# A 16-step transformer block on eight cores: its first half pipelined anew

## The edit

- The weights: only the u weights (and `Wax`) are cast before step 0; k comes in step 0, v and q in step 1, g in step 2. The 33 casts of feed-forward weights are dealt anew: 7 of them behind the load of `w_out` (4 before), and the last 15 are issued one at a time in AC(8) and GU(8), each behind a named matmul group; before, the last 11 were issued together in AC(8).
- VectorE's order in a step: `dve_bx` of the step before comes after the first two convolutions, and its four scans stand between the convolutions and products of this step. Nothing of them is left at the step's end.
- The tanh of the input gate goes to an SBUF tile `gate_i` instead of back into its PSUM bank, and TensorE's next gate matmuls wait for that tanh, not for VectorE's product.
- ScalarE: the first `act_ucb` comes ahead of the first square of the next tile, `act_ucb` runs two channels ahead.
- TensorE does three k groups ahead of the first gate. The first residual loads of tile 8 no longer wait for the samples' `xn2` and tile 9's sum of squares.
- The V stores move from SyncE's queue to GpSimd's, the V loads of tiles 5 to 7 behind the first half. The decode samples' cache pieces get four buffers instead of three.

```diff
 EARLY_AT = {g: i for i, g in enumerate(EARLY)}
-FCAST = [(0, 4), (4, 11), (11, 22), (22, 27), (27, 33)]
-FCASTS = {2: (0, 3), 3: (3, 6), 4: (6, 8), 5: (8, 10), 6: (10, 12), 7: (12, 14), 8: (14, 18), 9: (18, 22), 10: (22, 33)}
+FCAST = [(0, 4), (4, 11), (11, 18), (18, 22), (22, 27), (27, 33)]
+FCASTS = {0: (0, 1), 1: (1, 2), 2: (2, 4), 4: (4, 5), 5: (5, 6), 6: (6, 7), 7: (7, 8), 8: (8, 11), 9: (11, 18)}
 
...
         halo_t = view(mem_q, 0, [128, 4, SUB])
-        kpc = [view(mem_q, 8192 + 4096 * i, [128, 2, 512], BF16) for i in range(2)] + [Kr[:, 0:2, 3, :]]
-        vpc = [view(mem_q, 8192 + 4096 * i + 2048, [128, 2, 512], BF16) for i in range(2)] + [Kr[:, 2:4, 3, :]]
+        gate_i = view(mem_q, 8192, [128, 4, SUB])
+        kpc = [view(mem_kv, 20480 + 4096 * i, [128, 2, 512], BF16) for i in range(4)]
+        vpc = [view(mem_kv, 20480 + 4096 * i + 2048, [128, 2, 512], BF16) for i in range(4)]
 
...
             elif d == 0:
-                sp.wait_ge(*pe_x.at(9, 3))
                 sp.wait_ge(*pe_proj.at(8, "g", 3))
-                sp.wait_ge(*dve_smp.at("xn2"))
             sp.dma_start(out=xres[d % 4], in_=xs[n, :, d, :]).then_inc(*xres_in[d % 4].on(n, d))
...
                         sp.dma_start(out=wi_s[a:a + 4].rearrange("a p k d -> p a k d"), in_=wres[:, a:a + 4, :, :]).then_inc(*wi_out.on(kind))
-                if n == 3:
+                if n == 5:
                     sp.wait_ge(*dve_smp.at("kf"))
...
                     sp.dma_start(out=o_lrus[:, :], in_=s_lst).then_inc(*smp_out.on("late"))
-                if n >= 4:
-                    for j in range(4):
-                        sp_vstore(sp, n, j)
-                    if n < 8:
-                        sp_vload(sp, n)
+                    sp_vload(sp, 4)
             sp_x(sp, 9, 0)
             sp_x(sp, 9, 1)
-            sp_vload(sp, 8)
+            for n in (5, 6, 7):
+                sp_vload(sp, n)
             sp_x(sp, 9, 2)
             sp_x(sp, 9, 3)
+            sp_vload(sp, 8)
             for n in range(8, LAST + 1):
...
             if c > 0:
-                pe.wait_ge(*dve_gates.at(n, "w", c - 1))
+                pe.wait_ge(*(act_gates.at(n, "i", c - 1) if n <= 8 else dve_gates.at(n, "w", c - 1)))
             elif 0 < n <= 8:
-                pe.wait_ge(*dve_gates.at(n - 1, "w", 3))
+                pe.wait_ge(*act_gates.at(n - 1, "i", 3))
             elif n == 0:
...
         def pe_step(pe, n):
-            after = groups(n)[4:]
+            every = groups(n)
             for j in range(4):
                 pe_group(pe, n, "u", j)
             if n >= 4:
                 pe_rv(pe, n)
+                for j in range(3):
+                    pe_group(pe, n, "k", j)
             if n == 3:
                 pe_smp_proj(pe)
+            slot = [("k", 3)], [("v", 0), ("v", 1)], [], [("v", 2), ("v", 3)]
             for c in range(4):
                 pe_gate(pe, n, c)
                 if n < 8:
                     pe_xs(pe, n + 1, c)
-                for kind, j in after[2 * c:2 * c + 2]:
-                    pe_group(pe, n, kind, j)
+                if n >= 4:
+                    for kind, j in slot[c]:
+                        pe_group(pe, n, kind, j)
                 if 4 <= n < 8:
...
                     pe_smp_scores(pe, p)
-                    if p > 0:
-                        pe_smp_values(pe, p - 1)
+                    if p > 1:
+                        pe_smp_values(pe, p - 2)
+                if n == 8 and c < 2:
+                    pe_smp_values(pe, 14 + c)
             if n == 2:
                 pe_smp_ssq(pe)
-            if n == 8:
-                pe_smp_values(pe, 15)
-            for kind, j in after[8:]:
+            for kind, j in every[12:]:
                 pe_group(pe, n, kind, j)
...
             act.wait_ge(*pe_gates.at(n, "x", c))
-            act.activation(out=bank(3), in_=bank(3), func=AF.Tanh, bias=b_x[:, c:c + 1], scale=0.5).then_inc(*act_gates.on(n, "i", c))
+            if 0 < n <= 8:
+                act.wait_ge(*dve_gates.at(n - 1, "w", c))
+            act.activation(out=gate_i[:, c, :] if n <= 8 else bank(3), in_=bank(3), func=AF.Tanh, bias=b_x[:, c:c + 1], scale=0.5).then_inc(*act_gates.on(n, "i", c))
 
...
             act.wait_ge(*pe_smp.at("qk", p))
-            if p >= 2:
-                act.wait_ge(*pe_smp.at("pv", p - 2))
-            act.activation(out=Es[p % 2], in_=bank(5)[:, 64 * (p % 2):64 * (p % 2) + 64], func=AF.Exp, scale=0.125).then_inc(*act_smp.on("E", p))
+            if p >= 3:
+                act.wait_ge(*pe_smp.at("pv", p - 3))
+            act.activation(out=Es[p % 3], in_=bank(5)[:, 64 * (p % 2):64 * (p % 2) + 64], func=AF.Exp, scale=0.125).then_inc(*act_smp.on("E", p))
 
         def act_step(act, n):
             act.preload_act_table_set("exp_and_others" if n < 8 else "gelu_apprx_tanh_and_others")
-            if n < 8:
-                act_sq(act, n + 1, 0)
             if n == 2:
                 act.wait_ge(*const_in.at("all"))
                 act.activation(out=s_xq, in_=xs_s, func=AF.Square).then_inc(*act_smp.on("xq"))
+            act_ucb(act, n, 0)
+            if n < 8:
+                act_sq(act, n + 1, 0)
+            act_ucb(act, n, 1)
             for c in range(4):
-                act_ucb(act, n, c)
-                if n >= 4 and c == 3:
-                    act_v(act, n, 0)
-                    act_v(act, n, 1)
                 act_tanh(act, n, c)
-                if n < 8 and c < 3:
-                    act_sq(act, n + 1, c + 1)
                 if n == 4 and c == 0:
...
                     act_smp_exp(act, 4 * (n - 4) + c)
+                if n < 8 and c < 3:
+                    act_sq(act, n + 1, c + 1)
+                if n >= 4 and c in (1, 2):
+                    act_v(act, n, c - 1)
+                if c < 2:
+                    act_ucb(act, n, c + 2)
             if n >= 4:
...
             dve.wait_ge(*act_gates.at(n, "i", c))
-            dve.scalar_tensor_tensor(out=w, in0=bank(3), scalar=1.0, in1=w, op0=ALU.add, op1=ALU.mult).then_inc(*dve_gates.on(n, "w", c))
+            dve.scalar_tensor_tensor(out=w, in0=gate_i[:, c, :] if n <= 8 else bank(3), scalar=1.0, in1=w, op0=ALU.add, op1=ALU.mult).then_inc(*dve_gates.on(n, "w", c))
 
...
             dve_u(dve, n, 1)
-            if n >= 4:
-                dve_rv(dve, n)
-                dve_valid(dve, n)
             dve_u(dve, n, 2)
             dve_conv(dve, n, 0)
             dve_u(dve, n, 3)
+            if n >= 4:
+                dve_rv(dve, n)
             dve_conv(dve, n, 1)
+            if n >= 4:
+                dve_k(dve, n, 0)
+            if 4 < n <= 8:
+                dve_smp_mask(dve, 4 * (n - 4) - 2)
+                dve_smp_mask(dve, 4 * (n - 4) - 1)
+            if n > 0:
+                for c in range(4):
+                    dve_bx(dve, n - 1, c)
+            if n >= 4:
+                dve_k(dve, n, 1)
+            dve_conv(dve, n, 2)
             if n == 3:
                 dve_smp_proj(dve)
+            if n >= 4:
+                dve_k(dve, n, 2)
+            if n > 0:
+                dve_scan(dve, n - 1, 0)
+            dve_conv(dve, n, 3)
+            dve_carry(dve, n)
+            if n >= 4:
+                dve_k(dve, n, 3)
             for c in range(4):
-                if n >= 4:
-                    dve_k(dve, n, c)
+                if n > 0 and c > 0:
+                    dve_scan(dve, n - 1, c)
                 dve_w(dve, n, c)
-                if 4 <= n < 8 and (n > 4 or c > 0):
+                if n == 4 and c == 0:
+                    dve_smp_new(dve)
+                if 4 <= n < 8 and 1 <= c <= 2:
                     dve_smp_mask(dve, 4 * (n - 4) + c - 1)
-                if n == 8 and c == 0:
-                    dve_smp_mask(dve, 15)
-                if n == 4:
-                    if c == 0:
-                        dve_smp_new(dve)
-                    if c == 3:
-                        dve_smp_gates(dve)
-                if c < 2:
-                    dve_conv(dve, n, 2 + c)
-            dve_carry(dve, n)
+                if n == 4 and c == 3:
+                    dve_smp_gates(dve)
+            if n == 5:
+                dve_smp_lru(dve)
+            if n == 3:
+                dve_valid(dve, 4)
             if n == 8:
-                for c in range(4):
-                    dve_bx(dve, 7, c)
-                    dve_scan(dve, 7, c)
-                    if c == 1:
-                        dve_q(dve, n, 0)
-                        dve_q(dve, n, 1)
-                    if c == 2:
-                        dve_q(dve, n, 2)
-                        dve_q(dve, n, 3)
+                dve_valid(dve, 8)
+                for j in range(4):
+                    dve_q(dve, n, j)
                 for j in range(4):
                     dve_g(dve, n, j)
                 dve_smp_end(dve)
-            elif n > 0:
-                for c in range(4):
-                    dve_bx(dve, n - 1, c)
-                    dve_scan(dve, n - 1, c)
```

(112 more changed lines are left out.)

## The program it belongs to

```python
xn = rmsnorm(xp, norm_mix)
u, gate, q, k, v = project_in(xn, w_in)              # five projections of 512
uc = causal_depthwise_conv(u, prev, conv_w, conv_b)  # width 4
r = sigmoid(block_diag(uc, w_a, b_a))
i = sigmoid(block_diag(uc, w_x, b_x))
log_a = -8.0 * r * softplus(-lam)
a = exp(log_a)
bx = sqrt(-expm1(2.0 * log_a)) * (i * uc)
h_t = a_t * h_{t-1} + bx_t                           # scan along the tokens
y_lru = h * gelu(gate)
# windows (128, 1), (512, 4), (2048, 16), combined by their softmax denominators
y_att = dilated_attention(q, k, v)
xp = xp + concat(rmsnorm(y_lru), rmsnorm(y_att)) @ w_out
xp = xp + (silu(xn2 @ w_gate) * (xn2 @ w_up)) @ w_down   # xn2 = rmsnorm(xp), d_ff = 2816
y = rmsnorm(xp, norm_final)
```

## Where the time went without the edit

| | before |
|---|---|
| time, median of 3 runs | 2150.84 us (2150.32 to 2151.13) |
| the profiled execution: its time, and its span | 2150.53 us, 2148.9 us |
| spans of the 8 cores | 2132.6 to 2148.9 us |
| PE busy | 1840.0 us (86%) |
| DVE busy | 1082.3 us (50%) |
| ACT busy | 909.2 us (42%) |
| POOL busy | 473.4 us (22%) |
| granted TensorE clock, mean of the core | 0.930 |

### Its profile

How to read it: one execution, slowest core, us unless ns; L and a number is a source line. 1 busy time by engine, 2 the same in 40 slices (tenths; PEclk the granted TensorE clock), 3 DMA queues, 4 the chain that set the end, 5 groups by cost and what they waited for, 6 DMA issues and landing times.

```text
span 2148.9 us, 36362 instructions; the slowest of 8 cores (2132.6 to 2148.9 us)
## 1 busy us (share of the span) xinstructions
PE 1840.0 (86%) x11819; PEld 895.4 (42%) x11819; DVE 1082.3 (50%) x1555; ACT 909.2 (42%) x1268; POOL 473.4 (22%) x536
## 2 busy tenths in 40 slices
PE   2556676766599999999999999999999999998897
PEld 0122333343245544554454445444544454454443
DVE  1676666663334752665275427542764365346212
ACT  1755556471235433634372436234623452254110
POOL 2573344131001200210032203210321132012001
PEclk8667888869799999999999999999999999998998
DMA  9294666478653365346525642664266436532543
GB/s 180 87 192 97 135 143 142 99 133 122 166 178 109 119 196 177 99 140 198 163 76 186 216 147 75 200 214 131 86 218 202 119 112 208 159 107 68 151 134 107
DMA packets 149958, 310.98 MB, mean 145 GB/s; under 512 B 20144, under 2 KB 25648, under 8 KB 149248
## 3 DMA queue, kind: packets, MB, share of 16 engines
q1 hardware_dynamic: 135008, 261.46, 40.0%
q0 software_dynamic: 14768, 47.20, 12.5%
HBM read 301.86 MB, written 57.32 MB: 167 GB/s over the span
## 4 chain that ended last, share of the span: by engine, by line
PE 69%; DVE 13%; issue 6%; DMA 6%; ACT 4%; POOL 1%; DVEq 1%; ACTq 0%; POOLq 0%; SPq 0%
PE psum L819 26%; PE psum L711 12%; PE psum L619 11%; PE psum L758 5%; PE psum L693 3%; DMA mem_g<-xs 2%; PE psum L616 2%; DMA mem_r<-xs 2%; DVE mem_w L1344 2%; DVE mem_w L1366 2%; PE psum L663 2%; PE psum L632 1%; DVE mem_o L1366 1%; DVE mem_g L1497 1%; DVE mem_w L1360 1%
## 5 line engine op out<-in xcount | busy, mean ns | idle before, releaser
L819 PE MATMUL psum<-mem_g,mem_r 128*128 128x512 bf16 x2816 | 629.1, 380 | 7.2 <-DVE mem_g L1516 7.2
L819 PEld LDWEIGHTS psum<-mem_g,mem_r 128*128 128x128 bf16 x2816 | 275.4, 98 | 342.3 <-issue 11.1
L711 PE MATMUL psum<-mem_g,mem_r 128*128 128x512 bf16 x1408 | 342.6, 380 | 15.8 <-DVE mem_g L1497 13.9
L1584 DVE TENSOR_TENSOR mem_g<-mem_q,psum 128x512 bf16<-128x512 f32 x176 | 120.9, 687 | 445.7 <-PE psum L819 372.0
L1192 ACT ACTIVATE mem_q<-psum 128x512 f32<-128x512 f32 x176 | 105.1, 597 | 453.6 <-PE psum L819 375.7
L1245 ACT ACTIVATE mem_g<-psum 128x1024 bf16<-128x1024 f32 x224 | 226.6, 1019 | 115.0 <-PE psum L663 103.5
L1841 POOL TENSOR_TENSOR mem_m<-mem_g 128x512 bf16<-128x512 f32 x64 | 82.5, 1289 | 734.2 <-DVE mem_g L1497 734.2
L619 PE MATMUL psum<-xn,mem_r 128*128 128x512 bf16 x896 | 209.0, 382 | 8.2 <-ACT mem_x L1075 7.6
L711 PEld LDWEIGHTS psum<-mem_g,mem_r 128*128 128x128 bf16 x1408 | 122.3, 97 | 154.2 <-issue 21.5
L758 PE MATMUL psum<-mem_q,mem_o 128*128 128x512 bf16 x512 | 124.0, 390 | 53.5 <-DVE mem_g L1511 38.1
L1174 ACT ACTIVATE mem_t<-mem_g 128x512 bf16<-128x512 f32 x64 | 40.3, 630 | 255.5 <-DVE mem_g L1511 255.5
(11 more groups left out here) (242 smaller groups left out, 2498.2 us busy)
## 6 DMA issues: line engine op xcount, KB each, us to landing
mem_r<-wf_s SPq DMA_DIRECT2D x528, 256.0 KB, 2.6
mem_r<-wi_s SPq DMA_DIRECT2D x140, 256.0 KB, 3.0
mem_r<-xs SPq DMA_DIRECT2D x36, 512.0 KB, 12.8
wf_s<-w_ffn POOLq DMA_DIRECT2D x33, 512.0 KB, 15.6
mem_g<-xs SPq DMA_DIRECT2D x64, 256.0 KB, 4.7
o_y<-mem_g SPq DMA_DIRECT2D x64, 256.0 KB, 3.4
mem_x<-xs SPq DMA_DIRECT2D x28, 512.0 KB, 4.2
mem_kv<-Vscr SPq DMA_DIRECT2D x12, 768.0 KB, 4.8
```

Source lines behind the costliest of these rows:

```text
L711: m = pe.matmul(bank(dbank(n, d)), lhsT=ring[:, slot_of(n, k), j, :], rhs=hmid[:, f, :], start=(f == 0), stop=(f == NFF - 1))
L819: m = pe.matmul(bank(gu_bank(f, w)), lhsT=ring[:, slot_of(n, k), kc, :], rhs=xn2[:, kc, :], start=(kc == 0), stop=(kc == 7))
L1584: dve.tensor_tensor(out=hmid[:, f, :], in0=sg[f % 2], in1=bank(gu_bank(f, "u")), op=ALU.mult).then_inc(*dve_ffn.on(n, "h", f))
```

## Forecast, written ahead of the run

The first half and its seam, roughly the first 560 us, were taken to hold the end, with TensorE nearly full behind; 28 + 45 + 42 - 9 = 106 us saved gives 2045 us, range 2015 to 2082.

## Measured

Change in run time: -2.6%.

| | before | changed |
|---|---|---|
| time, median | 2150.99 us (2150.32 to 2151.23) | 2094.71 us (2092.64 to 2098.85) |
| ratio, 95% interval | | 0.9742 (0.9726 to 0.9758) |
| the profiled execution's span | 2148.9 us | 2091.0 us |
| granted TensorE clock of that core | 0.930 | 0.945 |

A forecast was written before the change was run, and what follows sets the result against it.

The forecast's parts named there:

- 28 at the start: Start: next tile's x lands after 43.87 us behind all weight casts; fewer casts and a later square save 28 us.
- 45 in the steps: First-half steps: scans moved into VectorE's waits, about 40 us a step instead of 47.9; about 45 us saved.
- 42 at tile 8's residual loads: Seam: residual loads of 49.58 us, issued early with the casts dealt out, should cost 7 us; 42 us saved.
- 9 in its gate and up stage: Tile 8's gate and up: cast traffic beside the weight ring, five casts close together; 9 us of ring waits charged.
- The named way to a slower kernel: Dealt casts starve tile 8's ring (60 us or more), in-order waits lengthen steps; near 2165 us; slower given 0.02.

## Looking back

### Why the gain was half of the forecast

The kernel has a first half of nine steps and then eight tiles of some 204 us each; beside the first half and the first of these tiles (tile 8), 33 DMAs cast the feed-forward weights from fp32 to bf16. The change took 56 us off 2151, and the forecast was 106, as a sum of four terms: 28 at the start, 45 in the steps, 42 at tile 8's residual loads, less 9 in its gate and up stage.

**Main cause of the gain.** It comes from the start, where the next tile's x no longer stands behind the casts of all projection weights, and from the steps, where VectorE's scans no longer stand ahead of the next step's u: 24.8 and 31.2 us of the 57.9 by which the profiled spans differ. Tile 8, where the forecast had a term of 42 us, took 241.6 us before and 240.9 after.

**The start: 28 forecast, 24.8 measured.** The first load of the next tile's x took 43.87 us, issued behind the casts of all projection weights, and 24.3 us with the other weights' casts moved into the steps; it landed 22.5 us earlier. With those casts alone put back ahead of the first step, x took 49.61 us, step 1 began at 74.4 us (73.6 before, 48.9 changed), and the kernel took 2114.7 us. The rest of the 24.8 lies behind that landing: the way from it to step 1, where ScalarE's new order stands, is 2.3 us shorter.

**The steps: 45 forecast, 31.2 measured; the mechanism right, the size too large.** The forecast was that the scans, moved from the end of the step into VectorE's waits, bring step 5 from 47.9 to 40 us, and save 6 to 8 us in each of steps 3 to 8. Step 5 came to 40.2. But only steps 3 to 5 saved that much (5.7, 6.9 and 7.7 us); steps 6 and 7 saved 4.5 and 3.4, step 8 went from 46.6 to 47.7, and steps 1 and 2 saved 3.9 together. Before, TensorE stood 48.6 us in all until VectorE had emptied the banks of u, as u stood behind four scans. In the changed kernel this wait is gone (no row of it in the view of TensorE's waits); with VectorE's old order alone put back it was there again (44.9 us), steps 1 to 8 took 375.7 us instead of 317.4, and the kernel 1.001 times the time before. The gain is smaller than that wait because others remain or are new. TensorE's two waits for ScalarE sum to 49.6 us (57.3 before), and three for VectorE, for the reciprocal roots that scale V and for the decode samples, sum to 36.1 us, where there was 1.1 before. Between steps the engine that is waited for is ScalarE: VectorE waits for its reciprocal root, 4.9 and 6.9 us at the start of steps 6 and 7 (VectorE's timeline), where it did not wait before:

```profile
236.65 1.98 DVE L1297 TENSOR_TENSOR mem_m<-psum,rstd_m 128x512 f32<-128x512 f32 x3 [4.88 <-ACT rstd_m L1023]
...
277.30 1.29 DVE L1297 TENSOR_TENSOR mem_m<-psum,mem_g 128x512 f32<-128x512 f32 x2 [6.85 <-ACT mem_g L1023]
```

**Tile 8, the step that failed: 42 saved and 9 given back forecast, 0.7 us measured on the slowest cores and 6 on the median.** The forecast took the casts away from the place where they held the residual, and did not price the places to which they went. With the 22 casts from tile 8's attention on left out, and with them SyncE's waits for their data, tile 8 took 204.4 us, as a later tile does, and the kernel 2058.7. The change took none of that traffic out of the tile; it even moved seven more casts in, 22 instead of 15. Slowest cores, us:

| tile 8 | before | changed | without the 22 casts |
|---|---|---|---|
| attention, to the issue of the fifth residual load | 87.0 | 103.8 | 90.6 |
| from there to the first gate matmul | 73.9 | 41.0 | 33.0 |
| gate and up | 80.8 | 96.1 | 80.8 |

1. The residual: 42 forecast, 32.9 measured. The forecast read the 49.58 us wait as that of loads issued late, which the change issues early. But the residual comes in eight loads. SyncE's queue in the kernel before shows that the first four, which the change moves, were out at 480.92; they landed within 4.4 us. TensorE ran on until 521.6 and then stood 38.1 us for the second four, which were issued from 509.15 on, behind 11 casts, and which can be issued only when an earlier residual has been used:

```profile
480.92 2.56 SPq L463 DMA_DIRECT2D mem_g<-xs  x4
...
509.15 2.45 SPq L463 DMA_DIRECT2D mem_g<-xs  x2
```

```profile
PE psum L758 <- DVE mem_g L1511: 38.1, 1, 38.1
```

   The change leaves this dependence alone. What it changed is how many casts stand beside these four loads at once. Their number, size and median us to landing, before, changed, and without the 22 casts:

```profile
mem_g<-xs SPq DMA_DIRECT2D x4, 256.0 KB, 47.6
```

```profile
mem_g<-xs SPq DMA_DIRECT2D x4, 256.0 KB, 18.0
```

```profile
mem_g<-xs SPq DMA_DIRECT2D x4, 256.0 KB, 3.4
```

   Even with no casts this stretch took 33.0 us, so 40.9 was the most that could be had there.

2. The attention: nothing forecast, 16.8 paid. Seven casts are now issued behind w_out, four before, and the forecast gave them no price. With the seven dealt over the steps instead, the stretch took 90.6 us, so they cost 13.2. (But 6.8 of that came back at the residual, and the whole kernel was 5 us faster on the median, with overlapping intervals.) In the changed kernel TensorE stood 5.1 us there for w_out (1.6 before) and 10.2 us in two pauses with no wait that the profile shows (1.8 before). The other 3.6 us of this stretch are not the casts'; TensorE waits there 7.6 us for the V load, which it did not before.

3. The gate and up stage: 9 charged, 15.3 paid. Without that stage's nine casts it took 80.8 us again, as before. Of the 15.3, 11.9 are TensorE's waits for the ring, and 3.4 are matmuls that ran longer, at a granted clock of 0.93 in the stage instead of 1.00.

```profile
PE psum L812 <- DMA mem_r<-wf_s: 11.9, 2, 6.3
```

How a cast stops a ring load can be read from the DMA view. In the changed kernel's window from 560 to 600 us, where five casts are issued one after another:

```profile
DMA packets 2249, 6.88 MB, mean 172 GB/s; under 512 B 329, under 2 KB 329, under 8 KB 2153
...
q0 software_dynamic: 192, 3.15, 62.9%
q1 hardware_dynamic: 2057, 3.74, 32.2%
...
mem_r<-wf_s SPq DMA_DIRECT2D x14, 256.0 KB, 18.7
```

and in the run without that stage's nine casts, from 560 to 596 us:

```profile
mem_r<-wf_s SPq DMA_DIRECT2D x21, 256.0 KB, 2.6
```

The columns of a queue are packets, MB and the share of 16 engines; those of an issue the number, the size and the median us to landing. A ring load lands in 18.7 us instead of 2.6. Of the 2249 packets 96 are of 8 KB or more. These are the cast queue's: its 3.15 MB make 32 KB for each, and each holds an engine for 0.629 x 40 us x 16 / 96 = 4.2 us; its other 96 packets are small. The ring's queue carries 1.8 KB a packet on the mean, so that a 256 KB ring load is eight or nine packets on each engine. If the two queues take turns, eight turns behind the cast queue are 17 us when every second one falls to a small packet, and 34 when none does. This is an estimate from these rows, and the 18.7, with 26.4 for the longest load, lies within it. The Trainium skill, "DMA: Bandwidth & Descriptors", section "Queues, rings and completion order", says that each DMA engine goes round its queues packet by packet; the landing times are of the size that this would give, though no view here shows the turns of one engine or whether the page's packets are the ones that the profile counts, and no run changed the packet size. Eight ring tiles of 1.72 us of TensorE's time each (eight matmuls; the chain has 13.81 us for 64) cover 14 us, so loads of 18.7 us and more stop TensorE even where the mean share of the DMA engines is 0.9 and not 1.

**Sum.** 24.8 + 31.2 + (32.9 - 16.8 - 15.3) + 1.3 = 58.1 us, but for rounding the 57.9 between the two spans. The misses are 3 at the start, 14 in the steps, and 32 at tile 8, of which 9 are the residual's, 17 the attention's that had no price, and 6 the gate and up stage's.

**The named way to a slower kernel** was that the casts starve the ring for 60 us and the steps lengthen. Both halves have some truth: the stage of the ring lengthened, by 15 us, and without VectorE's new order the steps would have lengthened by 22 us. With the order in, neither turned the sign.

**Left open.** In the changed kernel TensorE stood 7.1 us in the middle of a matmul group at 409 us, with no wait on the profile, while the seven casts were running. Six of its eight cores have such a pause of 1.9 to 9.0 us, and six of the kernel before, with four casts there, of 1.8 to 6.0; no core has one in the run with the seven moved out or in the one without the 22. So it comes with the casts; by what route was not tested. No run had the nine casts spread evenly in fact: with looser gates four of them were bunched within 2 us behind GpSimd's wait for another tile's x, and that kernel took 2101 us. And no run had VectorE's new order without the other edits of the steps.

### What to carry to other kernels

Before a wait on a DMA is called the price of its late issue, look up in the queue which of its loads is waited for, when it was issued, and what traffic ran beside it; here the early issue helped loads that nobody waited for. Take as its price what the engine stood (38.1 us here) and not the length of the load (49.58). Traffic that is moved can be paid again where it goes, as here in a stage whose mean DMA share had been 0.58: leave the transfers out in one run, and the difference bounds what any dealing of them can win (36 us here). And where a step's engines hold each other up in a ring, one engine's order can be worth more than the whole gain, so that the parts of such a change should not be priced one by one.

### What was unexpected of the hardware

Five 512 KB casting DMAs in a row, each some 3.5 us apart, made the 256 KB loads of another queue land in 18.7 us instead of 2.6, at a mean DMA share of 0.88 over the stage. The granted TensorE clock of that stage fell with the waits, from 1.00 to 0.93, so the casts cost there once by the wait and again by slower matmuls: 83.25 us busy for the 369 matmuls that took 79.84 before.
